# The conditioning sums of the input projection move from VectorE to GpSimd in a hybrid decoder layer

## The diff under test

The 96 sums of the input projection are taken out of VectorE's stream and made by GpSimd. VectorE does one in a single instruction (multiply by the scalar, add to the accumulator). GpSimd does it in two: it multiplies the slot of `araw` in place by the scalar, waits for that, and adds the slot to the accumulator. GpSimd clears the gate's accumulator after the other 64 sums, as its program order now has it. The first norm's sums ahead of the projection and the 32 sums of the second gate during `up` stay on VectorE.

```diff
@@ GpSimd
+            def ada(a, first, count):
+                for n in range(count):
+                    done = first - 2 * KT + n
+                    row, half = n // 2, n % 2
+                    cols = slice(half * AW, (half + 1) * AW)
+                    gp.wait_ge(s_a[done % RING], (done // RING + 1) * 16)
+                    gp.wait_ge(s_ada, first + n - 1 + 4)
+                    slot = araw[:, done % RING]
+                    st.then(gp.tensor_scalar(slot, slot, csilu[:, row:row + 1], None, ALU.mult))
+                    gp.tensor_tensor(a[:, cols], a[:, cols], slot, ALU.add).then_inc(s_ada, 1)
+
             gp.wait_ge(s_red, 8)
             init_acc(acc, SH2)
             init_acc(acc_c, SC2, s_acc_c)
+            gp.wait_ge(s_csilu, 1)
+            gp.wait_ge(s_acc, 48)
+            ada(acc, PH["hq_hf"].ada0, 32)
+            gp.wait_ge(s_acc_c, 16)
+            ada(acc_c, PH["hi"].ada0, 32)
             gp.wait_ge(s_red, 9)
             init_acc(acc, G1)
+            gp.wait_ge(s_acc, 64)
+            ada(acc, PH["aq_ak"].ada0, 32)
@@ VectorE
-            def stream(name, acc_of=None, row0=0, tiles_at=0, cols_at=0, between=None):
+            def stream(name, tiles_at=0, cols_at=0, between=None):
...
                             if between:
                                 between(g, j)
-                            if ph.ada:
-                                a = j - AHEAD
-                                ada(acc_of, i * 8 + (ph.ada0 + a - 1 + 4), a % RING,
-                                    i * 32 + ((ph.ada0 - 2 * KT + a) // RING + 1) * 16, i * 4 + (row0 + 4 * g + a // 2), a % 2)
-
-            dve.wait_ge(s_acc, 48)
-            stream("hq_hf", acc, 0, HQ)
-            dve.wait_ge(s_acc_c, 16)
+            stream("hq_hf", HQ)
...
-            stream("hi", acc_c, 0, 0, 0, shift2)
-            stream("hg", acc_c, 8, HG)
-            dve.wait_ge(s_acc, 64)
-            dve.wait_ge(s_redc, 5)
-            stream("aq_ak", acc, 0, AQ)
+            stream("hi", 0, 0, shift2)
+            stream("hg", HG)
+            stream("aq_ak", AQ)
```

More of the change, by code:

```diff
@@ L1056, in rope @@
                     dve.tensor_tensor(heads, heads, rtmp8[0:ROT], ALU.add).then_inc(s_rope if part else s_rope0, 1)
-            stream("av", None, 0, 0, HEADS * DH,
+            stream("av", 0, HEADS * DH,
                    lambda g, j: rope(0, j - AHEAD - 2) if g == 1 and AHEAD + 2 <= j < AHEAD + 5 else None)
```

## What the kernel has to compute

```python
mod = silu(c) @ w_ada + b_ada
sh1, sc1, g1, sh2, sc2, g2 = split(mod, 6)          # 2048 each

h = rms_norm(x, norm1_w) * (1 + sc1) + sh1           # x: 256 x 2048
proj = h @ w_in                                      # w_in: 2048 x 7168
y_mix = concat(dilated_attention(proj), hgrn2(proj)) @ w_out
x = x + g1 * y_mix

h = rms_norm(x, norm2_w) * (1 + sc2) + sh2
u = causal_depthwise_conv(h @ w_up)                  # w_up: 2048 x 11264
x = x + g2 * ((silu(gate(u)) * up(u)) @ w_down)
return rms_norm(x, final_norm_w)
```

## Baseline

| | |
|---|---|
| time, median of 2 runs | 1460.63 us (1456.25 to 1465.01) |
| span of the profiled execution | 1456.0 us |
| TensorE busy | 1280.0 us (88%) |
| VectorE busy | 1095.4 us (75%) |
| ScalarE busy | 579.6 us (40%) |
| GpSimd busy | 34.0 us (2%) |
| chain of waits that ended last | PE 82%, DVE 10%, DMA 4%, issue 2%, ACT 2% |

### Profiler output for the unedited kernel

How to read it: one execution, slowest core, us unless ns; L and a number is a source line. 1 busy time by engine, 2 the same in 40 slices (tenths; PEclk the granted TensorE clock), 3 DMA queues, 4 the chain that set the end, 5 groups by cost and what they waited for, 6 DMA issues and landing times.

```text
span 1456.0 us, 20962 instructions
## 1 busy us (share of the span) xinstructions
PE 1280.0 (88%) x6797; PEld 1096.8 (75%) x6797; DVE 1095.4 (75%) x1473; ACT 579.6 (40%) x626; POOL 34.0 (2%) x54
## 2 busy tenths in 40 slices
PE   0118999999997778698799999999999999999995
PEld 0117888888875777487688888888888888888884
DVE  5988997989867897865688888888877776545443
ACT  2104443444441344243454444444444444333342
POOL 3001000000000010000000000000000000000000
PEclk9658999999997899899899999999999999999998
DMA  9886998999952000276287777777766667666662
GB/s 372 351 350 217 398 388 320 369 357 383 368 174 87 0 0 0 87 224 224 106 286 243 231 232 242 233 238 230 229 195 188 189 194 254 196 192 193 196 190 86
DMA packets 136467, 328.11 MB, mean 225 GB/s; under 512 B 9526, under 2 KB 9815, under 8 KB 131427
## 3 DMA queue, kind: packets, MB, share of 16 engines
q1 hardware_dynamic: 134592, 316.71, 64.1%
q0 software_dynamic: 1280, 8.59, 1.6%
q10 hardware_dynamic: 546, 2.20, 0.4%
HBM read 323.26 MB, written 4.19 MB: 225 GB/s over the span
## 4 chain that ended last, share of the span: by engine, by line
PE 82%; DVE 10%; DMA 4%; issue 2%; ACT 2%; DVEq 0%; ACTq 0%; SPq 0%
PE bank L685 33%; PE bank L687 16%; PE bank L709 9%; PE bank L710 9%; PE bank L711 9%; DMA astart<-in_w_ada 3%; DVE acc L913 2%; PE bank L666 1%; DVE msk L1127 1%; DVE proj L1153 1%; PE bank L810 1%; PE bank L760 1%; PE bank L799 1%; ACT junk L516 1%; DVE htmp L972 1%
## 5 line engine op out<-in xcount | busy, mean ns | idle before, releaser
L685 PE MATMUL bank<-h,whi 128*128 128x512 f32 x2048 | 719.3, 397 | 8.1 <-DVE wlo L990 7.3
L990 DVE TENSOR_TENSOR wlo<-wraw,whi 128x1024 fp32r<-128x1024 f32 x404 | 493.7, 1224 | 280.9 <-ACT whi L480 278.8
L480 ACT ACTIVATE whi<-wraw 128x1024 fp32r<-128x1024 f32 x408 | 431.5, 1060 | 608.3 <-PE bank L687 346.6
L687 PE MATMUL bank<-h,wlo 128*128 128x256 f32 x2048 | 572.0, 279 | 0.0
L685 PEld LDWEIGHTS bank<-h,whi 128*128 128x128 f32 x2048 | 386.9, 189 | 99.6 <-DVE wlo L990 8.0
L687 PEld LDWEIGHTS bank<-h,wlo 128*128 128x128 f32 x2048 | 388.1, 190 | 0.0
L709 PE MATMUL bank<-whi,act_hi 128*128 128x512 f32 x352 | 137.0, 389 | 0.3 <-DVE evt L1210 0.3
L711 PE MATMUL bank<-whi,act_lo 128*128 128x512 f32 x352 | 136.9, 389 | 0.0
L710 PE MATMUL bank<-wlo,act_hi 128*128 128x512 f32 x352 | 136.9, 389 | 0.0
L709 PE MATMUL bank<-whi,h 128*128 128x512 f32 x256 | 103.0, 402 | 13.3 <-DVE wlo L990 10.7
L710 PE MATMUL bank<-wlo,h 128*128 128x512 f32 x256 | 102.1, 399 | 0.0
(11 more groups left out here) (196 smaller groups left out, 1024.3 us busy)
## 6 DMA issues: line engine op xcount, KB each, us to landing
wraw<-in_w_up SPq DMA_DIRECT2D x176, 512.0 KB, 3.8
araw<-in_w_ada SPq DMA_DIRECT2D x128, 512.0 KB, 5.8
wraw<-in_w_in SPq DMA_DIRECT2D x112, 512.0 KB, 5.8
wraw<-in_w_down SPq DMA_DIRECT2D x88, 512.0 KB, 4.2
astart<-in_w_ada SPq DMA_DIRECT2D x32, 1024.0 KB, 7.2
wraw<-in_w_out SPq DMA_DIRECT2D x32, 512.0 KB, 3.9
x<-in_x ACTq DMA_DIRECT2D x1, 2048.0 KB, 18.5
x<-in_x POOLq DMA_DIRECT2D x1, 2048.0 KB, 8.6
```

What stands on the lines that cost most here:

```text
L480: act.activation(whi[:, slot], wraw[:, slot], ACT.Copy).then_inc(s_hi, 1)
L685: pe.matmul(out, whi[:, slot, k, cols], h[:, kk].rearrange("p a t -> p (a t)"), start=(kk == 0), stop=False, skip_group_check=True)
L687: last = pe.matmul(out[:, 0:SEQ], wlo[:, slot, k, cols], h[:, kk, 0, :], start=False, stop=(kk == KT - 1), skip_group_check=True)
L990: dve.tensor_tensor(wlo[:, slot], wraw[:, slot], whi[:, slot].bitcast(F32), ALU.subtract).then_inc(s_lo, 1)
```

## Forecast, written ahead of the run

Transfers bound the kernel before at 2.81 us; GpSimd would set the pace after, 3.7 us plus 1.2 us subtraction, 4.9 us per round, 200 us more, about 180 us with some hidden: 1640 us, range 1535 to 1700.

## Measured

Run time went up by 16.1%.

The changed kernel takes 1695.59 us (median of 2 runs, 1695.52 and 1695.66), 1.161 times the time before (95% interval 1.155 to 1.168): 235 us slower. The profiled execution took 1695.52 us, its span is 1693.7 us against 1456.0 us.

A forecast was written before the change was run, and what follows sets the result against it.

The forecast's parts named there:

- GpSimd's pace becomes everyone's pace: Input projection: with an in-order loader queue and four ring slots, weight loads and TensorE fall to GpSimd's pace, 86 us for 3.7 us.
- Taking the sums from VectorE gains nothing: During the 96 sums: VectorE's 1.22 us subtraction and 1.28 us sum fit into 2.81 us, so removing sums gains nearly nothing.
- The multiply at about 1.0 us: GpSimd's first instruction per sum: one pass over 1024 elements, about 1.0 us by interpolation from a copy and a memset.
- The add at up to 2.1 us: GpSimd's second instruction per sum: it reads two operands, so one pass to two, 1.0 to 2.1 us.
- 0.3 us of waiting per instruction: GpSimd, twice per sum: an instruction waits about 0.3 us for the one before.
- The subtraction would stand in the round: VectorE's two-operand subtraction may not run beside GpSimd's reads: round 3.7 + 1.2 = 4.9 us, 200 us more; 65%.
- Something hidden at the end: The last four sums overlap the units without sums, so the loss is taken as about 180 us.
- Transfers set the pace before: Kernel before, during the 96 sums: DMA 96% to 100% busy, each unit and its sum loading 1 MB in 2.81 us.

## Looking back

### Why the prediction was right in its time, and where a step of it was wrong

The prediction said 1640 us, between 1535 and 1700; the kernel took 1695.6 us. The direction, the mechanism of the loss and the range held, but the time lies near the upper end, and two terms of the sum were wrong, the multiply and the subtraction, and partly cancelled. That the time came inside the range is in part luck: with the multiply at 1.0 us and the subtraction hidden, as it was, the same sum gives a loss of 86 us where 235 us were measured.

**The main cause.** The time is lost because one sum costs GpSimd 5.28 us, 2.84 us for the multiply, 2.39 us for the add and the gaps between, where the kernel before needed 2.81 us for a sum and a weight unit together. 96 x (5.28 - 2.81) = 237 us; the sums last 520 us where they took 271 us, and at the end of the input projection the kernel is 231 us late, of 238 us between the spans. With the multiply left out and only the add on GpSimd, the kernel took 1518.7 us and that point came 177 us earlier; with the multiply over half of each row it took 1638.8 us, and the point came 57 us earlier.

**GpSimd's pace becomes everyone's pace: right.** The prediction said that a loader with one queue in order and a ring of four slots would bring weights and TensorE down to GpSimd's pace. In the changed trace the loader issues a weight load 0.4 us after each add ends, ScalarE waits 4.1 us for the load issued one round before, and TensorE waits for VectorE behind it. From 160 to 560 us the loader waited 320 us, all of it for sums of GpSimd's. DMA fell from 96 to 100% busy to 61%.

**Taking the sums from VectorE gains nothing: right.** VectorE was busy for 27% of the stretch from 250 to 370 us after the change, 32.4 of 120 us, and nothing came of it. No run takes the sums from VectorE without giving them to GpSimd; but TensorE was busy throughout the sums before, and VectorE did not hold it up.

**The multiply at about 1.0 us: wrong, and the step that failed.** It was interpolated from a copy of 256 elements (0.44 us) and a memset of 2048 (1.80 us), which gives 0.76 ns per element. The multiply measures 2.84 us, and 1.57 us over half the row, 2.5 ns per element. It isn't the scalar's form (2.77 us with a constant), nor VectorE (2.84 us with no, one or two subtractions that begin after it; only where one already runs at its start is it longer, up to 4.9 us, which makes the mean 2.90 us). The Trainium skill ("GPSIMD Engine Reference", "4.1 Engine selection") calls one-input operations on GpSimd roughly line-rate; here the one-input multiply is slower than the two-input add, and the measurement decides. The trace before had a row nearer to it, GpSimd's conversion of 1024 float32 elements to bytes, 3.2 us (busy us, mean ns, then the idle time before it):

```profile
L423 POOL CAST lvm<-lvl 128x1024 uint8<-128x1024 f32 x1 | 3.2, 3162 | 16.3 <-DMA rtmp<-in_positions 16.3
```

Here the time of a copy said little of that of a multiply.

**The add at up to 2.1 us: close.** It measures 2.39 us. The Trainium skill ("GPSIMD Engine Reference", "3.1 Elementwise — side-by-side cycle accounting") has 4.5 us for an add over 2048 elements; half of that, as an estimate for 1024, is near this row.

**0.3 us of waiting per instruction: too much.** Taken from a DMA issue behind a memset, it was 0.08 us in the trace (302.55 + 2.84 = 305.39, the add starts at 305.47), and less behind the add.

**The subtraction would stand in the round, the time of one sum and one unit of weights, with 1.2 us: wrong here, though the exclusion is real.** VectorE's subtraction reads two operands, and it does not run beside GpSimd's add: one that started 0.45 us into an add took 2.99 us instead of 1.23 and ended 1.08 us after the add. With only the add on GpSimd the two took turns, the add at 3.38 us instead of 2.39, the subtraction at 3.42 instead of 1.23. The Trainium skill ("SBUF — State Buffer", "Who interferes with whom") says that a VectorE instruction with two SBUF inputs contends with a GpSimd instruction that reads SBUF; these rows agree. But the multiply shuts VectorE out only in its first 1.0 us (a subtraction that starts 0.8 us into it ends 2.2 us after the multiply's start, one that starts 1.07 us into it takes its plain 1.23 us), and in nearly all rounds the subtraction falls into the other 1.9 us, where it costs the multiply nothing. So the round is GpSimd's own 5.28 us, and not 3.7 + 1.2 = 4.9 us: 1.8 us too little for the multiply and 1.2 us too much for the exclusion. When the subtraction was made twice, the input projection ended 47 us later, 0.5 us per round, and not 118 us.

**Something hidden at the end: right and small.** The sums last 249 us longer, the input projection ends 231 us later; the difference, 18 us, lies in a start 4 us earlier and in 14 us less from the last sum to the end of the projection, a stretch in which units of weights come without sums.

**Transfers set the pace before: misread.** DMA was 96 to 100% busy, but the waits of the kernel before show ScalarE waiting for TensorE's slots (93 us), the loader longest for slots of weights (101 us), and its chain lies on TensorE there. The pace, 2.81 us, was the same either way, so the sum did not suffer.

What stays open: why the multiply needs 2.5 ns per element and lets VectorE in after 1.0 us. No run here shows its inside, and none writes the product anywhere but in place. The spans' last 7 us arise after the input projection, where the code of both is the same, nearly all of them in the 32 sums of the second gate: from the first to the end of the last, 341 us before and 348 us after, with TensorE busy throughout at a granted clock of 1.00 in both. The traces of all five experiments have the 348 us too, and the cause stays open. The kernel before alone varied by 18 us from chip to chip.

### What to carry to other kernels

Before work moves to an engine off the critical path, compare its own time per round with the round, and take that time from the same operation at the same width on that engine: here a copy suggested 1.0 us and the multiply took 2.84 us. Where loads go through one queue in order, each behind a slot that must come free, the slowest consumer of any load in it can set the pace of all of them. A shorter GpSimd instruction need not shorten the round: with the multiply cut to 1.89 us, VectorE's two-operand subtraction had nowhere to hide, the add grew by 0.8 us, and the kernel stayed at 1692 us.

### What the runs showed of the hardware

GpSimd's multiply by a scalar takes 2.84 us for 128 x 1024 float32 (2.5 ns per element), its two-operand add 2.39 us, and a two-operand multiply with the scalar broadcast along the row 1.89 us. A VectorE subtraction with two operands in SBUF takes turns with GpSimd's two-operand add (3.4 us each instead of 1.23 and 2.39 us) and with its two-operand multiply (it ends 1.09 us after that one's end), yet runs at full speed, 1.23 us, in the last 1.9 us of GpSimd's multiply by a scalar. A subtraction that already runs when the multiply by a scalar starts holds that one back: with two in a row it took 4.86 us. TensorE's granted clock fell from 0.96 to 1.00 of full speed to 0.85 to 0.88, a mean between its two levels (1.2 and 2.4 GHz), while it waited for units of weights a quarter to a third of the time (88.9 of 120 and 61.8 of 90 us busy). That followed from the waits; since GpSimd set the pace it should have cost nothing further, which no run shows by itself.
